# A hybrid block and a two-layer network on eight cores: the first four stages in one block, and the tail's reciprocal roots applied to the products' sums

**Profile.** How to read it: one execution, slowest core, us unless ns; L and a number is a source line. 1 busy time by engine, 2 the same in 40 slices (tenths; PEclk the granted TensorE clock), 3 DMA queues, 4 the chain that set the end, 5 groups by cost and what they waited for, 6 DMA issues and landing times. The chain is left out here.

```text
span 1584.6 us, 19635 instructions; the slowest of 8 cores (1571.4 to 1584.6 us)
## 1 busy us (share of the span) xinstructions
PE 1280.2 (81%) x7782; PEld 1078.0 (68%) x7782; DVE 812.1 (51%) x1456; ACT 497.0 (31%) x949; POOL 184.3 (12%) x136
## 2 busy tenths in 40 slices
PE   2689969899978999998756777650477899999998
PEld 2577755777756666775644666540366899999997
DVE  2756844344434577777548898555795200032001
ACT  3623323555521344446340233225011201011010
POOL 0200000000000000000004144551732000000000
PEclk8889989899988999999888888885688999999999
DMA  6256540222217444443264533208997789988995
GB/s 188 69 178 193 159 150 14 68 67 67 80 54 228 134 118 127 126 120 95 92 206 139 177 125 135 115 30 197 196 208 196 213 262 293 281 260 240 294 290 168
DMA packets 105654, 251.65 MB, mean 159 GB/s; under 512 B 18518, under 2 KB 51926, under 8 KB 102872
## 3 DMA queue, kind: packets, MB, share of 16 engines
q1 hardware_dynamic: 99196, 221.23, 48.7%
q10 hardware_dynamic: 3456, 16.04, 3.0%
q0 software_dynamic: 2912, 13.14, 2.4%
HBM read 222.30 MB, written 28.07 MB: 158 GB/s over the span
## 5 line engine op out<-in xcount | busy, mean ns | idle before, releaser
L2431 PE MATMUL tail_acc<-tail_h,tail_ring 128*128 128x130 f32 (+1 forms) x1792 | 206.3, 279 | 7.1 <-ACT tail_h L2396 7.1
L2431 PEld LDWEIGHTS tail_acc<-tail_h,tail_ring 128*128 128x128 f32 x1792 | 205.8, 195 | 7.6 <-issue 7.6
L200 PE MATMUL diff_half<-hH,wH 128*128 128x512 f32 x256 | 108.1, 422 | 24.3 <-DVE wL L138 8.0
L1182 PE MATMUL out_half<-out_mixH,out_wH 128*128 128x512 f32 x192 | 84.5, 440 | 37.3 <-DVE out_wL L1141 20.3
L200 PE MATMUL diff_half<-hH,wL 128*128 128x512 f32 x256 | 103.0, 403 | 0.0
L200 PE MATMUL diff_half<-hL,wH 128*128 128x512 f32 x256 | 103.0, 402 | 0.0
L2431 PE MATMUL tail_acc<-tail_g,tail_ring 128*128 128x128 f32 (+1 forms) x832 | 96.4, 275 | 0.0
L2431 PEld LDWEIGHTS tail_acc<-tail_g,tail_ring 128*128 128x128 f32 x832 | 94.7, 191 | 0.0
L200 PE MATMUL mlstm_half<-hH,wH 128*128 128x512 f32 x192 | 80.8, 421 | 12.8 <-DVE wL L138 11.3
L138 DVE TENSOR_TENSOR wL<-w_stage,wH 128x1024 fp32r<-128x1024 f32 x44 | 55.6, 1271 | 67.8 <-ACT wH L133 58.6
L2512 DVE TENSOR_TENSOR tail_g<-tail_acc,tail_gate 128x130 f32<-128x130 f32 (+1 forms) x44 | 12.9, 293 | 146.5 <-PE tail_acc L2431 146.5
(11 more groups left out here) (380 smaller groups left out, 2648.4 us busy)
## 6 DMA issues: line engine op xcount, KB each, us to landing
tail_ring<-in_w_ffn_in SPq DMA_DIRECT2D x88, 512.0 KB, 5.8
diff_w_ada<-in_w_ada SPq DMA_DIRECT2D x60, 512.0 KB, 4.7
w_stage<-in_w_in SPq DMA_DIRECT2D x36, 512.0 KB, 5.5
y_mlstm<-in_w_ada SPq DMA_DIRECT2D x36, 512.0 KB, 6.2
tail_ring<-in_w_ffn_out SPq DMA_DIRECT2D x32, 512.0 KB, 5.6
tail_ring<-in_conv_w_in SPq DMA_DIRECT2D x24, 512.0 KB, 5.6
tail_ring<-in_ssm_w_out SPq DMA_DIRECT2D x16, 512.0 KB, 8.7
prepared_tables<-prep_tables ACTq DMA_DIRECT2D x4, 1740.0 KB, 7.2
```

The costliest lines, as they stand in the source:

```text
L200: last = pe.matmul(bank(n, c0, c1), w[:, b, k * P:(k + 1) * P], s["rhs"](x, k)[:, c0:c1], start=(k == 0 and w is self.wH and x == 0), stop ...
L1182: last = pe.matmul(banks[n % HALVES][:, :], w[:, t % 2, k * P:(k + 1) * P], x[:, k, b * BANK:(b + 1) * BANK], start=(k == 0 and x is mixH ...
L2431: last = pe.matmul(acc[t % NACC][:, s["c0"]:W], ring[:, n % RING, j * P:(j + 1) * P], s["rhs"][:, k, s["c0"]:W], start=(k == 0), stop=(k = ...
```

**Starting point.**

- median of the runs, us (3 runs): 1585.44 (1584.2 to 1587.64)
- the profiled execution, us: 1587.03
- its span on the slowest core (core 3), us: 1584.6
- spans of the eight cores, us: 1571.4 to 1584.6
- PE busy: 1280.2 us (81%)
- PE weight loads (beside the matmuls): 1078.0 us (68%)
- DVE busy: 812.1 us (51%)
- ACT busy: 497.0 us (31%)
- POOL busy: 184.3 us (12%)
- DMA: 251.65 MB, mean 159 GB/s

**Computes.**

```
h = rmsnorm(x) ; proj = h @ w_in                       # 36 tiles of 128 output columns
mem  : kv = rmsnorm(mem) @ w_mem_kv ; softmax(q km) vm * silu(z_c)
mlstm: conv, silu, q k v, gates, chunked recurrence    * silu(z_m)
diff : causal differential attention                   * silu(z_d)
x = rmsnorm(x + concat(y_m, y_d, y_c) @ w_out)
layer 0: x += g1 * glu(s5(mod(rms(x)))) ; x += g2 * swiglu(mod(rms(x)))
layer 1: x += g1 * conv_mixer(mod(rms(x))) ; x += g2 * swiglu(mod(rms(x)))
out = rms(x)
rms(x) = x * rsqrt(mean(x*x) + eps) * gain ;  mod(h) = h * (1 + scale) + shift
```

**Change tried.**

**First block.** One `nc.Block` holds start, memory, mlstm and diff; tiles lie at fixed places of one map of SBUF. `Stream.plan` lets ACT and DVE split the first tile of the following stage beside the last one of this stage. `start` is ordered anew, and the constants of mlstm are loaded during the memory stage.

```
-        with nc.Block() as block:
...
+            with nc.Block() as block:
+                start(nc, a, env, block)
+                memory_mixer(nc, a, env, block)
+                mlstm_mixer(nc, a, env, block)
+                diff_mixer(nc, a, env, block)
...
         def act_program(act, side):
-            split_hi(act, tiles[0])
+            if first_split:
+                split_hi(act, tiles[0])
             for i, s in enumerate(tiles):
                 if i + 1 < len(tiles):
                     split_hi(act, tiles[i + 1])
+                elif following is not None:
+                    split_hi(act, following)
...
+                        if c0 == 0 and s.get("rhs_ready") is not None:
+                            pe.wait_ge(*s["rhs_ready"](k))
```

```
+        s["load"](sp, 2)
+        for k in range(HEADS, KD):
+            x(k)
+        for n in range(3, 2 * HEADS):
+            s["load"](sp, n)
...
+        for j in range(3):
+            dve.wait_ge(*A.after(f"square{2 * j + 1}"))
+            dve.tensor_tensor(sq[:, 2 * j % 4, :], sq[:, 2 * j % 4, :], sq[:, 2 * j % 4 + 1, :], ALU.add).then_inc(V.sem, 1)
+            yield
...
+                dve.tensor_tensor(hL[:, k - 1, :], xn[:, (k - 1) % 4, :], hH[:, k - 1, :].bitcast(F32), ALU.subtract).then_inc(V.sem, 1)
...
-                for k in range(0, KD, 2):
-                    pool.wait_ge(*A.after(f"hi{k}"))
-                    pool.tensor_tensor(hL[:, k, :], xn[:, k % 4, :], hH[:, k, :].bitcast(F32), ALU.subtract).then_inc(L.sem, 1)
```

```
-    HALVES = 6
+    HALVES = 4
...
-                for m in range(1, KD - 1):
-                    pool.wait_ge(squared, m + 1)
-                    if m > 1:
-                        pool.wait_ge(summed, m - 1)
-                    pool.tensor_tensor(acc[:, :], acc[:, :], sq[:, :], ALU.add).then_inc(summed, 1)
...
+                def add_square(m):
+                    pe.wait_ge(squared, m + 1)
+                    for c0 in range(0, S, BANK):
+                        last = pe.matmul(total[:, c0:c0 + BANK], ones[:, :], (acc, sq)[m % 2][:, c0:c0 + BANK],
+                                         start=(m == 0), stop=(m == KD - 1))
+                    last.then_inc(summed, 1)
                 for t in range(TILES):
+                    if t >= KD + 3:
+                        add_square(t - KD - 3)
```

```
+        def scale(act, n, m, c0, gain, residual, dst):
+            act.wait_ge(*residual)
+            act.activation(dst[:, m, c0:W], xw[:, m, c0:W], ACT.Copy, scale=gain).then_inc(norm_h[n].sem, 1)
+
+        def times_rstd(dve, name, b, m, c0, width, sem_):
+            dve.tensor_tensor(scaled[b][:, m % 2, c0:width], sums(name)[:, c0:width], rstd[:, c0:width], ALU.mult).then_inc(sem_, 1)
...
+                        c1 = W1 if s["rhs"] is hw else W
...
+                    late = {("ffn", 0, 0, 0): (0, 0), ("conv", 0, 0): (1, 0), ("ffn", 1, 0, 0): (2, HALO)}.get(s["name"])
+                    if late is not None:
+                        add_square(pe, late[0], KD - 1, late[1])
...
-                        act.activation(gate[:, i % 2, c0:W], sums(("ffn", n, 0, i))[:, c0:W], ACT.Silu).then_inc(ffn_a[n].sem, 1)
+                        act.activation(gate[:, i % 2, c0:W], scaled[0][:, i % 2, c0:W], ACT.Silu,
+                                       bias=scaled[0][:, i % 2, W:W1]).then_inc(ffn_a[n].sem, 1)
...
-                        dve.tensor_tensor(gw[:, i, c0:W], sums(("ffn", n, 1, i))[:, c0:W], gate[:, i % 2, c0:W],
-                                          ALU.mult).then_inc(ffn_v[n].sem, 1)
+                        times_rstd(dve, ("ffn", n, 1, i), 1, i, c0, W, ffn_v_sem)
+                        dve.wait_ge(*ffn_v[n].after("b", i))
                         dve.wait_ge(*ffn_a[n].after("silu", i))
+                        dve.scalar_tensor_tensor(out=gw[:, i, c0:W], in0=scaled[1][:, i % 2, c0:W], scalar=sums(("ffn", n, 1, i))[:, W:W1],
+                                                 in1=gate[:, i % 2, c0:W], op0=ALU.add, op1=ALU.mult).then_inc(ffn_v_sem, 1)
```

More of the change, by code:

```diff
@@ L16 @@
 P = 128
+MAP_BYTES = 205 * 1024
 D = 1024
@@ L283, in build @@
                 tables = ScanTables(env, reads)
-                norms(nc, env, x1, acc, sq, xw, hw, ring, tables)
+                norms(nc, env, x1, total, xw, hw, ring, tables)
+                sums.close()
                 scan(nc, a, env, x1, hw, yw, ring, ring_landed, tables)
@@ new lines, in memory_mixer @@
+    FILLS = 3
+    rounds = [0] * (4 * len(tiles))
+    rounds[4] = 1
+    for h in range(HEADS):
+        for step in (5, 8, 10):
+            rounds[7 * h + step] = 1
+    s = env["stream"].plan(tiles, banks, rounds)
+    fills = lambda n: 1 + n % 2 + FILLS * any(7 * h + 5 in (2 * n, 2 * n + 1) for h in range(HEADS))
+    m = env["modulation"]
+    env["mem_outs"] = (A.after("o0", HEADS - 1), V.after("o1", HEADS - 1))
+    wh = env["wh"] = at("mlstm_w", 184, [P, HEADS, 3 * P])
+    wif = env["wif"] = at("gate_w_if", 190, [P, HEADS, 3 * 8])
@@ new lines, in mlstm_mixer, with _ @@
+    for n in range(4 * HEADS + 1):
+        rounds[13 + 2 * n] = 1
+    s = stream.plan(tiles, banks, rounds)
+    env.update(head_y=V.after("y", HEADS - 1), head_normed=V.after(f"n{TQ - 1}", HEADS - 1), head_skip=A.after("skip", HEADS - 1))
+    @block.sync
+    def _(sp):
+        sp.wait_ge(env["modulation"].summed, ADA_MEM)
+        sp.dma_start(whT, a["w_qkvT"].rearrange("h e n d -> e h n d")).then_inc(in_t, 16)
+        s["sp"](sp, ahead=[a["w_in"][20], a["w_in"][12]])
+    block.gpsimd(pool_program)
@@ new lines, in diff_mixer @@
+    ss = at("squares", 189, [P, TQ])
+    lv, future = at("lam_in", 190.75, [HALF, 4]), at("future", 191.5, [P, P])
+    half, po = env["halves"]
+    sc = [env["four"][:, m * S:(m + 1) * S] for m in range(2)]
+    tp = [env["two"][:, b * BANK:(b + 1) * BANK] for b in range(2)]
+    in_l, in_c = sem("lam_landed"), sem("diff_c_landed")
+    L = Steps(sem("lam_steps"), ["prod", "sum", "exp", "diff", "lam", "gain"])
+    A = Steps(sem("diff_act"), ["e0", "e1"])
+    AP = Steps(sem("diff_transposes_copied"), ["pt"])
@@ new lines, in wait_beside @@
+    def wait_beside(pe, i):
+        for r in range(i, -1, -1):
+            if r < i and extras(r) is not None:
+                what, h, b = extras(r)
+                pe.wait_ge(*(AV.after(f"v{b}", h) if what == "v" else AY.after(f"y{b}", h)))
+                break
+        if i >= 2:
+            pe.wait_ge(*AP.after("pt", min(i, N + 1) - 2))
+    PARTS = 12
+    rounds = [0] * (4 * len(tiles))
+    rounds[4] = 1
+    for i in range(N):
+        rounds[PARTS * (i // TQ + 1) + i % TQ * PARTS // TQ] += 1
@@ new lines, in diff_mixer, with _, rest @@
+    for n in (1, 2, 2, 3):
+        rounds[4 * len(tiles) - 6 + n] += 1
+    s = stream.plan(tiles, [half], rounds, more=False)
+    m = env["modulation"]
+    lead = lambda n: 2 if n < PARTS // 2 else n % 2
+    fills = lambda n: lead(n) + (sum(rounds[2 * n:2 * n + 2]) if n >= PARTS // 2 else 0)
+    @block.sync
+    def _(sp):
+        sp.dma_start(lv[:, :], a["lam"]).then_inc(in_l, 16)
+        sp.dma_start(future[:, :], a["future"]).then_inc(in_l, 16)
+        def rest():
+            sp.wait_ge(*env["head_skip"])
+            sp.wait_ge(*env["head_normed"])
+            sp.dma_start(cB[:, :], env["c_d"].to_broadcast([P, D])).then_inc(in_c, 16)
+            yield from m.loads(sp, wada, ADA_DIFF)
+        s["sp"](sp, filler=rest(), fills=fills)
+        for h in range(HEADS):
+            gate.store(sp, h)
```

1846 lines of the change are left out of this document (919 added, 927 removed).

**Effect.** The edit saved 3.1% of the run time.

| | before | after |
|---|---|---|
| median of the runs, us | 1584.82 (4 runs) | 1537.49 (1533.29 to 1571.32, 4 runs) |
| ratio, 95% interval | | 0.9691 [0.9664, 0.9718] |
| the profiled execution, us | 1587.03 | 1537.28 |
| its span on the slowest core, us | 1584.6 (core 3) | 1535.5 (core 0) |
| spans of the eight cores, us | 1571.4 to 1584.6 | 1515.9 to 1535.5 |

The account below looks back on a forecast made before the run. PE, busy 81% of the span, was held by gaps at stage ends and norms and the low clock behind them. Gains of 16.3 + 12.6 + 8.8 + 2.0 + 15.5 = 55.2 us from 1587.0 gave 1532, range 1518 to 1550.

Parts of the forecast that it names:

- Start, forecast 16.3: Start up to the memory stage's first half: reordered loads, squares and splits gain 16.3 us, bounds 8 and 19.
- The rival of a chain that does not shorten: Start: DVE's serial work or late x leaves a gain of 5 in place of 16.3, 1543 us; chance 0.14.
- Memory to mlstm, 12.6: Boundary of memory and mlstm: PE's 11.34 us gap and 1.8 of clock go, less 0.5 for gate weights.
- The wait for the gate weights: Start of mlstm: the transposed gate weights' load, now behind the 36th sum, should just fit; charged 0.5 us, at most 4.
- The third rival: Stage boundaries: late gate weights, stores or shared banks hold PE at two of three, half of 21.4 us, 1543; chance 0.07.
- mlstm to diff, 8.8: Boundary of mlstm and diff: gap of 8.02 and 1.4 us of clock go, less some 0.6 for shared banks; bound 5.
- project_out, 2.0: project_out: PE 9.0 us earlier and 1.5 of clock, less 5.2 and 3.3 for PE's sums; bounds loss 8, gain 6.
- Tail, 15.5: Tail: three norm gaps, 11.2 us, and 5.1 of clock go, late sums cost 0.7; bounds 8 and 17.
- the second rival: Tail: the weights' stream bounds it and PE waits for the ring, costing 10.7 us, 1543; chance 0.08.
- the odd columns: Rival: matmuls on hw's 131-word rows run slower; from 31 ns a record the gain is gone; chance 0.02.
- signs of being right: No PE gap over 1 us at three stage ends, clock 1.00 behind them, no ACT wait for sums in project_out, among others.
- a limit at 13/16: Rival on dense work's clock: a current limiter from three busy cores of a die; the trace disagreed; chance 0.01.

Follow-up runs that it names:

- e4: Changed kernel with SP issuing the loads of x 4 to 7 ahead of the load of kv tile 2: 1536.80 us.
- e6: Changed kernel without the split ahead of the next stage's first tile, all four stages still in one block: 1545.72 us.
- e7: Changed kernel with the low parts of h for even tiles made by POOL again: 1624.19 us; the two executions used 1540.51 and 1541.08.
- e3: Changed kernel with the first mlstm tile's weights loaded ahead of the modulation's last loads of the memory stage: 1536.87 us.
- e0: Control: the changed kernel run again with no edit, beside the other runs of its set: 1539.92 us.
- e5: Changed kernel with both loads moved early, the first mlstm tile's weights and x 4 to 7: 1529.85 us.
- e2: Changed kernel with project_out and norms as before: POOL adds the squares, six PSUM banks, PE's sums in the norms: 1538.92 us.
- e1: Changed kernel with the tail of before, second_tail word for word: 1552.22 us.
- e8: e5 with mlstm's transposed gate weights loaded after 34 sums of the modulation, not 36: 1541.68 us over all executions, 1524.65 over the four used.

**Why the prediction was right, and where it was not.**

*Start, forecast 16.3.* Measured 13.7 between the medians, 10.2 to the slowest core. kv came at 21.0 to 24.8 us (25 forecast), and x 7 landed at 30.3 to 35.8 (36 forecast). The step that failed is the next one, "ACT copies weights 4 first (to 43), squares 6 and 7 (to 45)", with the root at 51.0 built on it: on core 0 ACT had copied those weights at 49.0 and squared at 50.9. The prediction asked when x lands, not that kv tile 3's weights land behind it, that DVE's third sum stands behind their split, nor that PE's kv product and with it ACT stand behind that sum. The Exp began 4.3 us late on the median core and 8.0 on core 0 (54.2 and 57.9 for 49.9); e4, where it begins at 49.3, takes this away. Before the change it began at 54.3, so on the median core the root came no earlier at all, where 5.3 us had been counted on. The gain lies behind it: from the Exp's start to the first copy it took 39.4 us before and 26.4 after, 13.0 us for 11.0 forecast (28.4, from 49.9 to 78.3). Of these the split ahead gives 6.8 (e6) and taking POOL out 3.5 (e7). That the part came near its forecast is in part luck: one half gave nothing, the other more than was asked. The rival of a chain that does not shorten fell.

*Memory to mlstm, 12.6.* The gap went, 12.7 us between the medians; but the sentence "The split is done and the constants have landed, so 11.34 goes" gave the moved split for nothing. It named no work behind it on ACT and no load behind SP's fills, and there the memory stage lost 3.4 us (5.4 on the slowest core; e3, e6). Net 9.3. The wait for the gate weights, charged 0.5, shows on no core in the profile above; it is 0.6 us on one core of e0, and 0.4 to 2.6 us on three cores of e3 and four of e5, where the memory stage is shorter. The third rival, "The boundaries only change their cause", had this shape at one of three ends, by another cause than it named.

*mlstm to diff, 8.8.* 9.7.

*project_out, 2.0.* By e2 2.1: 5.1 ahead of the last product (5.3 forecast), 3.0 behind it (3.3). PE's last three sums start 1.72 us apart, as forecast. The rest of the 4.1 is open but for some 1 us of the first gap. ACT does wait for PE's sums there, for 6.85 and 8.95 us, which the prediction said it would not; PE has no gap by it.

*Tail, 15.5.* 15.9 between the medians, 15.1 by e1; no gaps, and clock 1.00 behind the norms. SP still waits for PE 176 times, 257.6 us in all, so the ring was full and the second rival fell; the odd columns fell by the group's 274 ns; the last norm took 8.3 us for 8.6.

*In all.* 55.2 forecast; 52.7 between the medians of the cores' last products, 49.1 between the slowest cores. By the table core 0 falls short of the forecast by 6.1 us in the start, 5.4 in memory, 2.9 in the scan and 1.6 in the tail, and has 9.9 more in the other columns, so misses offset each other. Of these the start and memory are explained, and the part of project_out that is not POOL's and the scan's 2.9 are open. The scan took 113.6 to 123.8 us over all cores and kernels, so 2.9 is within its scatter. Of the signs of being right three failed: PE has gaps over 1 us at the ends of the stages (2.66 us ahead of memory on every core, and 2.5 to 4.2 ahead of the last L689), the clock behind the first of them is 0.72, and ACT waits for sums in project_out.

**What to carry to other kernels.**

Work that is moved ahead of a boundary stands in a queue: read what stands behind it on its own engine, and what its transfer stands behind on the issuing engine, before it is priced at nothing. Take the forecast of a burst of loads from the core where it lands last, since the metric is the slowest core. Where eight cores scatter, compare stretches between marks and the median core: here the stretches told 2 us apart, while the cores came out of the start up to 11 us from each other.

**What the hardware showed that I had not expected.**

The prediction said that dense work has a clock of 1.00, and that the trace doesn't agree with a limit at 13/16. That was too strong. In the profile of the control e0 cores 0 and 1 ran at 0.81 from 140 to 200 us and again from 240 to 260, with PE busy for all of it, while cores 2 and 3 of the same die had 1.00 from 140 to 200; rows of core 1, then of core 2:

```profile
140.00:160.00 20.00, 20.00 (x71) 15.34 (x70) 12.29 (x15) 4.70 (x17) 0.00 (x0) 0.81 0.21 68
```

```profile
140.00:160.00 20.00, 20.00 (x83) 15.38 (x82) 13.71 (x17) 5.19 (x19) 0.00 (x0) 1.00 0.27 76
```

Memory and mlstm took 134.9 and 246.5 us on core 1, 10 and 8.5 more than the median of the changed kernel. The Trainium skill (TensorE: Matmul & The Clock Gate, Part 1) gives just this level, for the whole die, once three of its cores do dense work; here two cores of a die had it for a time and the two others had not, all eight had 1.00 in dense work in the tail, and no other profiled execution of this case shows the level on any core.

A clock can also fall without a gap: in e8 PE was busy through the gates' matmuls of 8 columns and behind them, and its clock over those 6 us was 0.72 on core 0 and 1.00 on core 3. That these matmuls are the cause is not shown; no run has them changed.
